# Row sizes of three streamed weights: w_proj_b in rows of 4 KB, w_out in rows of 2 KB, peer_wq in rows of 16 KB

### What does this kernel compute?

```python
h = layer_norm(x, ln_emb_g, ln_emb_b)
z = h @ w_in[i] + b_in[i]                       # split into eleven parts
y_na = neighbourhood_attention(na_q, na_k, na_v, na_rpb[i])
y_a = y_na @ w_proj_a[i]
o = gla_chunked(...)                            # forward and backward gated linear attention
y_b = o.reshape(bsz, s, GLA_V) @ w_proj_b[i]
merged = jax.nn.sigmoid(gate_a) * y_a + jax.nn.sigmoid(gate_b) * y_b
h = layer_norm(DEEPNORM_ALPHA * h + merged @ w_out[i], ln_a_g[i], ln_a_b[i])
ple = (p[i] @ w_ple[i]) * jax.nn.sigmoid(h @ w_ple_gate[i])
y_c = peer(h, peer_wq[i], peer_sub_keys[i], peer_u[i], peer_v[i])
h = layer_norm(DEEPNORM_ALPHA * h + y_c + ple, ln_b_g[i], ln_b_b[i])
```

### What does the change do?

w_proj_b and w_out are stored on the host as tiles of 2 and 4 planes: plane n of a tile holds columns n x 1024 (n x 512) onwards of all 128 rows, so that one row of a plane is 4 KB (2 KB) and contiguous. Each tile is still one transfer of 1 MB into the same slot, in the same place. peer_wq is stored so that rows p of tiles 2j and 2j+1 lie side by side, 16 KB, and both tiles come in one transfer of 2 MB into two neighbouring slots, when both are free. A pair that would wrap around the ring's end (slots 8 and 0) is read as two transfers of rows of 8 KB. The second tile of a pair has no semaphore of its own: TensorE waits on the first one's.

```diff
+IN_PARTS = {"pb": 2, "wo": 4}
...
-                whole = {"pa": w_proj_a, "pb": w_proj_b, "wo": w_out, "wq": peer_wq, "pg": w_ple_gate, "ple": w_ple}
+                whole = {"pa": w_proj_a, "pg": w_ple_gate, "ple": w_ple}
+                if m in IN_PARTS:
+                    parts, stored = IN_PARTS[m], {"pb": w_proj_b, "wo": w_out}[m]
+                    return (slot(AT[m, k]).rearrange("p (n c) -> p n c", n=parts),
+                            stored[k].rearrange("n p c -> p n c"))
...
             for pos, (m, k) in enumerate(STREAM):
+                if m == "wq" and k % 2 == 1 and pos % RING:
+                    continue
+                if m == "wq":
+                    wide = k % 2 == 0 and (pos + 1) % RING != 0
+                    sp.wait_ge(tile_used, pos + wide - RING + 1)
+                    a, z = k % 2 * D, (k % 2 + 1 + wide) * D
+                    sp.dma_start(ring[:, pos % RING * TILE:(pos % RING + 1 + wide) * TILE],
+                                 peer_wq[k // 2, :, a:z]).then_inc(landed[pos % RING], 16)
+                    continue
...
+            def beside(pos):
+
+                m, k = STREAM[pos]
+                return m == "wq" and k % 2 == 1 and pos % RING != 0
+
             def arrive(pos):
-                pe.wait_ge(landed[pos % RING], 16 * (pos // RING + 1))
+                at = pos - 1 if beside(pos) else pos
+                pe.wait_ge(landed[at % RING], 16 * sum(p % RING == at % RING and not beside(p) for p in range(at + 1)))
...
+    def in_parts(x, n):
+        return x.reshape(-1, P, n, D // n).transpose(0, 2, 1, 3)
+
...
-            "w_proj_a": a["w_proj_a"][0], "w_proj_b": a["w_proj_b"][0], "w_out": a["w_out"][0], "w_ple": a["w_ple"][0],
-            "peer_wq": a["peer_wq"][0], "w_ple_gate": a["w_ple_gate"][0],
+            "w_proj_a": a["w_proj_a"][0], "w_proj_b": in_parts(a["w_proj_b"][0], IN_PARTS["pb"]),
+            "w_out": in_parts(a["w_out"][0], IN_PARTS["wo"]), "w_ple": a["w_ple"][0],
+            "peer_wq": a["peer_wq"][0].reshape(KC // 2, 2, P, D).transpose(0, 2, 1, 3).reshape(KC // 2, P, 2 * D), "w_ple_gate": a["w_ple_gate"][0],
```

### Where does the old version spend its time?

The page is one execution under the profiler, slowest core; times in us unless marked ns, Lnnn a source line. Parts: engine busy times, 40 slices in busy tenths (PEclk is TensorE's granted clock), DMA queues, the critical chain, the costliest instruction groups (busy, mean ns, idle before and its releaser), DMA issues.

```text
span 768.2 us, 7065 instructions; the slowest of 8 cores (762.2 to 768.2 us)
## 1 busy us (share of the span) xinstructions
PE 532.2 (69%) x3067; PEld 242.3 (32%) x3067; DVE 187.7 (24%) x355; ACT 66.3 (9%) x110; POOL 106.4 (14%) x103
## 2 busy tenths in 40 slices
PE   1999987888997798777756566766655170077765
PEld 1557544455685442222100101101023070071000
DVE  5127000003120010000000001003857998720001
ACT  2234200000020020010000000001020000010000
POOL 0000300000000000000000000000051478845300
PEclk9968878777898998899555655656576555557555
DMA  8999999999999999999999999999999999999992
GB/s 257 341 340 338 340 341 340 337 346 344 340 340 334 344 335 342 343 336 340 344 330 344 343 338 341 337 334 343 340 340 328 343 339 343 340 337 328 346 338 88
DMA packets 35954, 254.27 MB, mean 331 GB/s; under 512 B 4584, under 2 KB 4712, under 8 KB 5098
## 3 DMA queue, kind: packets, MB, share of 16 engines
q1 hardware_dynamic: 26452, 189.68, 72.6%
q0 software_dynamic: 9472, 64.15, 24.6%
HBM read 257.92 MB, written 0.26 MB: 336 GB/s over the span
## 4 chain that ended last, share of the span: by engine, by line
DMA 55%; PE 28%; DVE 11%; issue 2%; ACT 2%; POOL 2%; DVEq 0%; POOLq 0%; ACTq 0%
PE psum L467 28%; DMA weight_ring<-w_in 21%; DMA x_normed<-peer_v,expert_index_once 7%; DMA weight_ring<-w_out 7%; DMA weight_ring<-peer_u,expert_index 6%; DMA weight_ring<-peer_wq 4%; DMA weight_ring<-w_proj_a 3%; DMA weight_ring<-w_ple_gate 3%; DMA weight_ring<-w_proj_b 3%; DVE weight_ring L1497 2%; POOL weight_ring L440 1%; DMA x_normed<-x_in 1%; DVE norm_stats L1112 1%; DVE h_features L1424 1%; DVE decays L1454 1%
## 5 line engine op out<-in xcount | busy, mean ns | idle before, releaser
L467 PE MATMUL psum<-h_features,weight_ring 128*128 128x160 f32 (+2 forms) x576 | 125.3, 398 | 18.3 <-DMA weight_ring<-w_in 18.2
L467 PEld LDWEIGHTS psum<-h_features,weight_ring 128*128 128x128 f32 (+1 forms) x576 | 105.1, 214 | 46.7 <-DMA weight_ring<-w_in 26.7
L467 PE MATMUL psum<-weight_ring,transposed_a 128*32 128x512 f32 x384 | 80.8, 936 | 45.8 <-DMA weight_ring<-w_ple_gate 20.6
L467 PE MATMUL psum<-weight_ring,h_features 128*32 128x512 f32 (+1 forms) x640 | 72.7, 580 | 6.3 <-DMA weight_ring<-w_in 6.3
L467 PE MATMUL psum<-decay_logs,decays 128*128 128x32 f32 (+2 forms) x160 | 30.5, 382 | 64.7 <-DVE decay_logs L1489 47.2
L1497 DVE SCALAR_TENSOR_TENSOR weight_ring<-weight_ring,x_normed 128x2048 f32<-128x2048 f32 x24 | 54.5, 2290 | 11.1 <-DMA weight_ring<-peer_u,expert_index 11.1
L467 PEld LDWEIGHTS psum<-decay_logs,decays 128*128 128x128 f32 (+1 forms) x160 | 30.0, 291 | 68.1 <-issue 49.0
L440 POOL DMA_INDIRECT x_normed<-peer_u,expert_index x4 | 6.7, 1683 | 321.4 <-DVE expert_index L1369 320.4
L467 PE MATMUL psum<-weight_ring,decay_logs 128*32 128x256 f32 (+1 forms) x192 | 46.6, 517 | 6.5 <-DMA weight_ring<-w_in 6.5
L440 POOL DMA_INDIRECT weight_ring<-peer_u,expert_index x24 | 41.0, 1706 | 33.2 <-DVE weight_ring L1497 26.2
L467 PE MATMUL psum<-weight_ring,expert_weight_sel 128*32 128x512 f32 x168 | 35.2, 950 | 14.8 <-DMA weight_ring<-peer_v,expert_index_once 13.7
(11 more groups left out here) (253 smaller groups left out, 384.0 us busy)
## 6 DMA issues: line engine op xcount, KB each, us to landing
weight_ring<-w_in SPq DMA_DIRECT2D x104, 1024.0 KB, 22.7
weight_ring<-w_proj_b SPq DMA_DIRECT2D x16, 1024.0 KB, 24.8
weight_ring<-w_out SPq DMA_DIRECT2D x16, 1024.0 KB, 25.9
weight_ring<-peer_wq SPq DMA_DIRECT2D x16, 1024.0 KB, 26.2
weight_ring<-w_ple_gate SPq DMA_DIRECT2D x16, 1024.0 KB, 26.0
weight_ring<-w_proj_a SPq DMA_DIRECT2D x8, 1024.0 KB, 26.8
x_normed<-x_in SPq DMA_DIRECT2D x2, 1024.0 KB, 8.3
weight_ring<-w_ple SPq DMA_DIRECT2D x2, 1024.0 KB, 38.2
```

The costliest lines, as they stand in the source:

```text
L467: return pe.matmul(dst, lhs, rhs, start=start, stop=stop, skip_group_check=True)
```

### What were the times without the change?

| | before |
|---|---|
| time, median of 3 runs | 769.85 us (769.37 to 770.98) |
| span of the profiled execution, slowest core | 768.2 us |
| spans of the eight cores | 762.2 to 768.2 us |
| PE busy | 532.2 us (69%) |
| DVE, ACT, POOL busy | 187.7, 66.3, 106.4 us |
| read from HBM by this core | 257.92 MB, 336 GB/s over the span |
| DMA packets | 35,954 |
| PE's share of the chain that ended last | 28% (DMA 55%) |

### Faster or slower?

Change in run time: +0.55%.

The changed kernel takes 774.22 us (median of 6 runs, 773.34 to 774.76) against 770.26 us for the kernel before (6 runs, 768.82 to 770.98): ratio 1.0055, 95% interval 1.0044 to 1.0066. It is slower by 4.0 us. The profiled execution's spans are 767.1 to 771.5 us over the cores, 762.2 to 768.2 us before.

What follows compares the result with a forecast made beforehand. The prediction took the kernel to be bound by DMA reads almost end to end. Unchanged bytes, 148 us times the rate change, with at most 4.5 us of either sign for placement, gave 769.5 us, range 764.5 to 775.

Steps and rivals of the forecast that it cites:

- If both cores of a pair draw against one shared limit, the row size leaves the rate alone.: Reads of the three changed weights: with a limit shared by two cores, changed packet sizes leave the DMA rate unchanged.
- The strongest way to slower: w_out's 2 KB rows leave each DMA engine a fixed gap per packet: 10% on 50 us, 775 us; slower 0.31.
- That the rate does hang on where a tensor lies is seen.: Weight reads: cores 4 and 5 dip to 325 and 327 GB/s; 3% over 148 us, 4.5 us at most, either sign.
- Late wide transfers and a later selection cost nothing.: peer_wq tiles asked for about 3 us late, VectorE's selection perhaps 2 us later: the DMA queue still never empties.
- The same bytes, 148 us, times the change in rate.: Three changed weights: 50.3 MB unchanged, 148 us at 340 GB/s; the effect is that time multiplied by the rate change.

### Why was the prediction wrong?

I forecast no change (769.5 us, chance of slower 0.31). The kernel became 4.0 us slower: 774.2 us.

The main cause is the packets of 2 KB for w_out. With w_out alone read in packets of 2 KB the kernel took 774.17 us against 770.87 us, ratio 1.0045 of the changed kernel's 1.0055; with w_out alone put back to rows of 8 KB it took 771.19 us, ratio 1.0006.

- **"If both cores of a pair draw against one shared limit, the row size leaves the rate alone."** This is the step that failed. w_out ran at 342 GB/s per core in rows of 8 KB, 321 in packets of 2 KB and 294 in packets of 1 KB. Whatever limit binds, it depends on the packet size. A tile's 128 rows are 8 for each of the 16 DMA engines, so 2 KB means 24 more packets per engine and tile, 384 over w_out's 16 tiles; its stage took 3.4 us more in the changed kernel, 8.9 ns per packet. Traces of three kernels with w_out at 8 KB (49.1 to 49.6 us) and of three with it at 2 KB (52.2 to 52.5 us) put the price at 7 to 9 ns. With w_out alone in packets of 1 KB (778.2 us, against 768.89 us for the kernel before) it was 896 packets and 8.0 us, 8.9 ns in the mean of the cores. For w_proj_b at 4 KB, 8 x 13 = 104 packets and 1.1 us give 10.6 ns, and for peer_wq at 16 KB, 4 x 14 = 56 packets fewer and -0.6 us give 11 ns. Their signs fit, but not much more can be read from them, as stages of unchanged weights differ by 0.5 us and more between traces: over all traces the two come to 7 to 13 and 9 to 21 ns. (Seven of peer_wq's eight pairs come in one transfer, so it has 896 rows fewer, not half of 2,048.) The Trainium skill, DMA: Bandwidth & Descriptors, section "Why small descriptors are slow (HBM only)", gives a fixed overhead of about 3 cycles per packet inside the DMA engine. The runs agree that a packet costs time beside its bytes; they don't show that it is paid there.
- **The strongest way to slower** named the right mechanism, "a fixed gap per packet that the shared limit doesn't hide", and over-sized it: 10% on 50 us, where the stage lost 7% (49.1 to 52.5 us). It deserved more than its chance of 0.31. The windows of the kernel before already reported a DMA share of 0.99 to 1.00. I read it as "saturated, so nothing changes", and it allowed "saturated, so every added nanosecond counts" as well, which is what the runs bore out. The 775 us that this rival gave is also the upper end of my range, and the 774.2 us lie just inside it. The same page of the Trainium skill, under "Specifications", names 512 B as the least transfer for line rate; here, with all cores reading, 2 KB already lost 6% of the rate (342 to 321 GB/s), and the measurement decides.
- **"That the rate does hang on where a tensor lies is seen."** It was not. Cores 4 and 5 had read w_proj_a at 325 and 327 GB/s; in the changed kernel, where w_proj_a was left alone, the same window shows 335 and 337, and in the five other kernels, which leave it alone too, 330 to 345. The dip varied from one trace to the next. The measured 4.0 us lie inside the 4.5 us that I allowed for this term, but by luck: they have another cause. Reading w_out in 2 KB packets laid row by row in place of planes 256 KB apart gave the same rate, 321 GB/s, and ratio 1.0039 against 1.0045.
- **Late wide transfers and a later selection cost nothing.** Right. TensorE gets peer_wq in pairs and works through four of its tiles and two small products in one piece of 11.42 us on the chain (one tile and 1.98 us before), and the chain's first gather starts at 563.5 us on the slowest core where it was 561.3 us. The DMA share was 1.00 in peer_wq's window on core 2, and 0.99 to 1.00 on every core between 525 and 560 us, so the reads went on. With w_out put back and the wide transfers kept, the ratio was 1.0006, interval 0.9995 to 1.0016.
- **The same bytes, 148 us, times the change in rate.** Right as a frame: the stages of the three weights changed by +1.1, +3.4 and -0.6 us, 3.9 us in all, and 4.0 us were measured (so near by some luck, as single stages scatter by 0.5 us and more between traces). The price of one packet was missing in it.

A rival that the profile itself suggests is a queue kept short, since SyncE needed 3.2 us to issue a w_out tile, not 0.33 us. With rows of 8 KB and each w_out tile asked for three tiles later, tiles landed 16.7 us after the issue (18.1 us in the changed kernel) and the kernel took 771.04 us, against 770.87 us for the kernel before, ratio 0.9999. So a short queue alone isn't the cause.

What stays open is where the time per packet is paid: in each DMA engine, or in what the two cores of a pair share. With packets of 1 KB the cores of three of the four pairs split unevenly (core 0 at 282 GB/s and core 1 at 311 over w_out; cores 4 and 5 at 292 and 295), yet the four pairs' sums lie within 585 to 593 GB/s, as they lay at 636 to 644 in three kernels with packets of 2 KB and at 679 to 695 in rows of 8 KB before. For each extra packet core 1 thus took 5 ns longer than before and core 0 11 ns. Equal sums from unequal cores speak for the shared part, but no run had one core of a pair reading by itself.

### What carries over to other kernels?

Where the DMA share is full for the whole kernel, count packets as well as bytes: here each packet that w_out's rows were cut into cost its engine 7 to 9 ns more at 2 KB, and 9 ns in the mean of the cores at 1 KB, and nothing hid it. At 4 and 16 KB the effect is too small for these runs to size well. Before forecasting that a layout change is neutral since a shared limit binds, ask whether that limit was ever seen at the new packet size. To tell the packets from the address pattern and from the queue's depth, change one and hold the packets' size: the pattern was changed at 2 KB, the depth at 8 KB, and each took one small edit here.

### What did the runs show of the hardware?

- **SyncE is held up by the number of packets, not by bytes.** A transfer of 1 MB took 0.33 us to issue in rows of 8 KB, and so did one of 2 MB in rows of 16 KB (median). In packets of 4 KB the median was 2.6 us, of 2 KB 3.2 us, of 1 KB 3.5 us with a maximum of 15.6 us. In w_out's windows at 2 KB the DMA share stayed at 0.98 or more on every core; at 1 KB, with tiles landing 14.4 us after the issue in the median, it fell to 0.93 on core 0.
- **With packets of 1 KB a pair's cores can be unequal.** Cores 0 and 1 read 276 and 310 GB/s in the same window, where packets of 2 KB gave 315 and 319. Three of the four pairs split so, cores 4 and 5 hardly (292 and 295 over w_out). In the four timed runs core 0's span was 5 to 7 us longer than core 1's in three and 2 us shorter in one. What decides which core gets more wasn't tested.
